# Order of the turned row, the first FFN pieces and the weight splits in an encoder block, with more dummy products

**Profiler page.** The page is one execution under the profiler, slowest core; times in us unless marked ns, Lnnn a source line. Parts: engine busy times, 40 slices in busy tenths (PEclk is TensorE's granted clock), DMA queues, the critical chain, the costliest instruction groups (busy, mean ns, idle before and its releaser), DMA issues.

```text
span 396.5 us, 4846 instructions; the slowest of 8 cores (391.5 to 396.5 us)
## 1 busy us (share of the span) xinstructions
PE 370.5 (93%) x1734; PEld 294.9 (74%) x1734; DVE 307.6 (78%) x353; ACT 248.9 (63%) x356; POOL 74.5 (19%) x68
## 2 busy tenths in 40 slices
PE   5599999999999989999998899998869999999994
PEld 5488878888888668876876687876747888788873
DVE  2657623846777986988789999999968999988993
ACT  1568433745556735654676897774857777677771
POOL 2187400000050761231445100000201000000001
PEclk9699999999999978999999999999969999999998
DMA  6999520740251882544738999999999999999921
GB/s 176 340 332 322 181 80 0 230 143 0 106 160 53 249 257 78 179 141 160 212 108 255 262 224 292 326 332 342 339 299 310 338 338 337 303 327 338 339 108 53
DMA packets 25544, 88.91 MB, mean 224 GB/s; under 512 B 2984, under 2 KB 3240, under 8 KB 25512
## 3 DMA queue, kind: packets, MB, share of 16 engines
q1 hardware_dynamic: 23616, 84.42, 66.4%
q10 hardware_dynamic: 1904, 4.18, 3.9%
HBM read 88.06 MB, written 0.52 MB: 223 GB/s over the span
## 4 chain that ended last, share of the span: by engine, by line
PE 53%; DVE 23%; ACT 9%; issue 7%; DMA 6%; SPq 0%; DVEq 0%; POOLq 0%; ACTq 0%; POOL 0%
DVE w_lo L966 12%; PE acc L1423 7%; PE acc L1417 7%; PE acc L1420 6%; PE acc L386 5%; PE acc L387 5%; PE acc L388 5%; DMA gate_bias<-in_b_branch 3%; ACT w_hi L743 3%; PE turn_ps L1489 3%; DMA raw<-in_weights 3%; PE wide L1400 2%; PE wide L1405 2%; PE wide L1399 2%; ACT fk L828 2%
## 5 line engine op out<-in xcount | busy, mean ns | idle before, releaser
L966 DVE TENSOR_TENSOR w_lo<-raw,w_hi 128x1024 fp32r<-128x1024 f32 x54 | 75.2, 1412 | 10.4 <-ACT w_hi L743 10.1
L966 DVE TENSOR_TENSOR w_lo<-raw_keys,w_hi 128x1024 fp32r<-128x1024 f32 x49 | 65.7, 1366 | 4.6 <-ACT w_hi L743 4.0
L743 ACT ACTIVATE w_hi<-raw 128x1024 fp32r<-128x1024 f32 x56 | 57.4, 1055 | 3.9 <-DMA raw<-in_weights 3.7
L743 ACT ACTIVATE w_hi<-raw_keys 128x1024 fp32r<-128x1024 f32 x50 | 51.2, 1053 | 0.7 <-PE acc L1423 0.6
L386 PE MATMUL acc<-w_hi,xg 128*128 128x512 f32 (+1 forms) x80 | 30.8, 385 | 7.2 <-DVE w_lo L966 7.2
L1237 POOL TENSOR_SCALAR stat<-stat 128x1 f32<-128x1 f32 x3 | 3.0, 989 | 159.7 <-ACT merged L960 91.1
L1296 POOL TENSOR_TENSOR prob<-prob,inv 128x1024 f32<-128x1024 f32 x11 | 20.8, 1893 | 56.1 <-DVE inv L1092 56.1
L387 PE MATMUL acc<-w_lo,xg 128*128 128x512 f32 (+1 forms) x80 | 30.5, 382 | 0.0
L388 PE MATMUL acc<-w_hi,xg 128*128 128x512 f32 (+1 forms) x80 | 30.5, 381 | 0.0
L966 DVE TENSOR_TENSOR w_lo<-raw_heads,w_hi 128x1024 fp32r<-128x1024 f32 x24 | 28.2, 1220 | 1.7 <-ACT w_hi L743 1.3
L1417 PE MATMUL acc<-w_hi,hT_hi 128*128 128x512 f32 x88 | 29.5, 417 | 0.0
(11 more groups left out here) (227 smaller groups left out, 848.1 us busy)
## 6 DMA issues: line engine op xcount, KB each, us to landing
raw<-in_weights SPq DMA_DIRECT2D x56, 512.0 KB, 8.9
raw_keys<-in_weights SPq DMA_DIRECT2D x50, 512.0 KB, 18.5
raw_heads<-in_weights SPq DMA_DIRECT2D x24, 512.0 KB, 19.1
raw_tail<-in_weights SPq DMA_DIRECT2D x10, 512.0 KB, 18.4
raw<-in_x_rows SPq DMA_DIRECT2D x8, 512.0 KB, 13.9
x_in<-in_x_blocks SPq DMA_DIRECT2D x6, 512.0 KB, 14.2
gate_bias<-in_b_branch ACTq DMA_DIRECT2D x6, 256.0 KB, 8.4
x_in<-in_x_blocks SPq DMA_DIRECT2D x4, 256.0 KB, 10.8
```

The lines of the kernel that those rows point to most:

```text
L743: act.activation(out, in_, ACT.Copy).then_inc(signal, 1)
L966: dve.tensor_tensor(out, whole, f32(high), ALU.subtract).then_inc(signal, 1)
```

**Old kernel.**

| what | before |
|---|---|
| time, median of 3 runs | 403.36 us |
| time of the profiled execution | 398.38 us |
| its span, slowest core | 396.5 us |
| spans of the eight cores | 391.5 to 396.5 us |
| mean granted TensorE clock of the eight cores | 0.97 to 0.979 |
| TensorE busy (share of the span) | 370.5 us (93%) |
| VectorE busy | 307.6 us (78%) |
| ScalarE busy | 248.9 us (63%) |
| moved by DMA | 88.91 MB, mean 224 GB/s |

**Reference program.**

```python
x = x + rmsnorm(merged @ w_out[l], g_mix_post[l])
h = rmsnorm(x, g_ffn_pre[l])
a, c = jnp.split(h @ w_ffn_in[l], 2, axis=-1)
x = x + rmsnorm((jax.nn.silu(a) * c) @ w_ffn_out[l], g_ffn_post[l])
```

**Change tried.** Both halves of x1 now come ahead of the turn of half one; one split is listed behind that turn; the first of the four pieces of FFN block 0 (which needs turn `x1_0` alone) comes between the two turns, with no refill of its own; the remaining held splits come behind turn `x1_1`. The row of dummy products at the step `residual` has 14 instead of 8.

```diff
-WARM_UP = (18, 8)
+WARM_UP = (18, 14)
...
         self.add("residual", ga, gb)
         for h in range(2):
             self.add("x1", h)
-            self.turn(f"x1_{h}")
+        self.turn("x1_0")
+        self.fill(lag=2)
+
+        keep_hidden = lambda j: lambda g, w: [("hidden", j, g, w)]
+        first, *others = self.pieces_of("ffn_in", ("ffn_in", 0), 4, keep_hidden(0))
+        self.put(first, lag=None)
+        self.turn("x1_1")
         self.fill(lag=0)
         self.add("x1_square")
-
-        keep_hidden = lambda j: lambda g, w: [("hidden", j, g, w)]
-        self.put_all(self.pieces_of("ffn_in", ("ffn_in", 0), 4, keep_hidden(0)))
+        self.put_all(others)
```

**Predicted.** TensorE was taken to bound the kernel at the seam and behind, weights next. Gains of 2.9 and 2.2 us (5.1) less 1.2 left 3.9: 398.4 to 394.5, plus half a microsecond, 395.0 us; range 391.5 to 401.0 us.

**After the run.** The edit hardly moved the run time (-0.47%).

The changed kernel takes 397.15 us (median of 20 runs), the kernel before 398.92 us (median of 20 runs on the same chip): a ratio of 0.9953, 95% interval 0.9931 to 0.9975, so 1.8 us less by the medians and 1.9 us by the ratio. Forecast were 395.0 us. The time lies in the range, but the gain is half of the 3.9 us of the sum. The ratios of this document compare fast runs alone and so aren't exactly the quotients of the medians beside them, and those from the chip of the first round of experiments, whose granted clock was low for long stretches in nearly every run (419.6 us for the kernel before), decide nothing.

What follows compares the result with a forecast made beforehand.

Steps and rivals of the forecast that it cites:

- the 3.9 us of the sum: Seam before the first FFN products: 5.1 us gained for the start of piece three, less 1.2 us, leaves 3.9 us.
- half a microsecond back for cores with late weights: Weight stream at the end: allowance for cores with less lead, raising the forecast from 394.5 to 395.0 us.
- Half two of x1 made ahead of the low part, first FFN product 2.9 us earlier.: VectorE at the seam: half two of x1 before the low part; piece one starts about 289.7, 2.9 us earlier.
- The second turn adds nothing.: TensorE at the seam: the second turn costs nothing extra, since it stood ahead of the products before as well.
- The clock stays at 1.00, worth 2.2 us.: First FFN pieces on TensorE: short idle stretches keep full clock; six pairs at 0.47 instead of 0.85 us, 2.2 us gained.
- The root of x1 comes late, minus 1.2 us.: ScalarE behind the seam: squares of x1 follow three splits, the first hidden piece waits for the root; 1.2 us lost.
- That leaves about 5 us, enough for the 3.9, though some cores may have less.: Last weights: landing near 380, first taken by ScalarE at 384.98; about 5 us of lead covers the 3.9 us gain.
- The strongest case for the other side: ScalarE splits and squares delay each other, clock falls at a later, longer stretch: 407 us; over 2% slower had 0.04.

Runs made afterwards that it cites:

- the first round of experiments: First timings on a low-clock chip: changed kernel with short loads 415.29 us, kernel before with them 420.59, with 14 dummies 419.28; changed kernel with 8 dummies 0.9976.

**Why the forecast of 3.9 us came out at 1.9 us.**

The kernel became 0.5% faster (397.15 against 398.92 us) because the first FFN product no longer waits for the second turn of the row (the transposition of its second half on TensorE). That the order does it, and not the longer row of dummy products, is shown: with the new order and the old 8 dummies the kernel took 0.9914 of the kernel before (0.9879 to 0.9950), with the old order and 14 dummies 0.9994 (0.9955 to 1.0032).

The forecast took 3.9 us off for the seam and gave half a microsecond back for cores with late weights. 3.9 us would be a ratio of 0.990; measured were 0.9953 (0.9931 to 0.9975). At the seam itself the gain was there. Two things made it smaller at the end: on four of eight cores the weights came late and took back 1.1 to 2.8 of 4.1 us, and on many cores the kernel before lost less to the clock than the one core that was read. A third is where the slowest core happened to stand when it reached the seam.

Step by step:

- **Half two of x1 made ahead of the low part, first FFN product 2.9 us earlier.** Right: 5.2 instead of 8.1 us behind the first dummy, on all eight cores of both profiles (5.23 to 5.25 and 8.04 to 8.10 us).
- **The second turn adds nothing.** Missed by 0.5 us: before, the turn lay ahead of the first product, and the 2.9 us had already counted it as gone; now it runs behind piece one, 0.55 us in TensorE's row (its weight loads begin at 291.89, those of the next piece at 292.44).
- **The clock stays at 1.00, worth 2.2 us.** Right that it stays, and right in size for the cores profiled before (seven at a mean clock of 0.72 from 286 to 298 us, now all at 1.00). In general this term was too large: in two further executions of the old order (with short loads, and with 14 dummies) eleven of sixteen cores had only half of that stretch (mean 0.86), so that the term is worth 1.1 us there, and one had none. The Trainium skill, page "TensorE: Matmul & The Clock Gate", section "Part 1: The HAM clock gate (the "warmup" mystery)", says that the array's clock is gated to half when it has been idle and that where the change falls differs from run to run; the traces agree, with the two lengths side by side in one execution.
- **The root of x1 comes late, minus 1.2 us.** Right in kind, too large: the SiLU of the first block waits 0.6 us for it, and the turn behind it 0.4 us. With 2.9 + 2.2 - 0.5 - 0.4 the seam is worth 4.2 us; measured were 4.1 us (100.0 to 95.9) on the four cores that keep it. As a sum for the seam 3.9 us was good, with one term too small and one too large.
- **"That leaves about 5 us, enough for the 3.9, though some cores may have less."** This is the step that failed: it takes the lead of the weights as enough. It was read from one core and from slices of 10 us. The trace has the last packet on that core at 381.0 us, 4.0 us ahead of the split that needs it, and on the others 2.2 to 8.1 us ahead; in the changed kernel four cores have 0.4 to 0.6 us left, and ScalarE waits there for the completion. Nor is the last piece the first to be late: the waits for DMA begin at 337 us on core 0 and at 346 us on core 3, when the lead of the stream is used up. A wait of ScalarE for a weight then reaches TensorE through the order of the list: the SiLU of a block stands behind the splits, and the last turn waits up to 2.3 us. The half microsecond allowed for this compares with 1.1 us over the mean of the eight cores (2.2 us on each of the four).

How much of the missing 2 us is the stream? With only half of each of the last 40 weight pieces loaded, on a chip where the changed kernel took 0.9938 of the kernel before (0.9911 to 0.9966), it took 0.9921 (0.9894 to 0.9947), and the kernel before with the same short loads 1.0012. All cores of the changed kernel then reached the last SiLU 95.9 us behind the first dummy, and no split waited for DMA, which shows the mechanism. The time shows 0.7 us of it, with intervals that overlap, on a chip where only two cores were held up. On the chip of the 20 runs the time of the profiled execution lost at most some 0.8 us: its slowest core, held up by 1.1 us, ended at 394.7 us, and a core that had waited for no weight ended at 393.9 us. Of the six held-up cores in the two profiles of the changed kernel five had come to the seam early (first dummy at 281.7 to 282.5 us) and weren't the slowest. So, as far as one trace and these medians can tell, the late weights are less than half of the missing 2 us.

The rest is of two kinds. One is the shorter half-clock stretch of some cores before: where it is short, there is 1.1 us less to win. The other lies ahead of the seam, where the change moves nothing: the slowest core comes to the seam earlier in one execution and later in the next (the last first dummy of the eight started at 284.1 to 287.3 us in seven profiles, whatever the kernel). From the profile before to the one after, the slowest core's span fell from 396.5 to 394.7 us: it took 3.1 us less from the first dummy to the last SiLU (100.1 to 97.0), but its first dummy came 0.9 us later (284.5 to 285.4), and what follows the last SiLU took 0.4 us longer (11.9 to 12.3; why is left open). Over the 20 runs of the changed kernel the slowest core was 2.95 us above the mean of the eight, over the runs of the other chip 2.0 us in the kernel before and 2.3 us in the changed one. How the 2 us divide among the three on the chip of the 20 runs stays open; short loads weren't timed there.

The strongest case for the other side (splits and squares in each other's way, a later stretch at half clock, 407 us) didn't come about: from the seam on the clock of the changed kernel holds at 1.00 on every core until past the last SiLU, and falls only at 387.5 to 392.0 us.

The six further dummies keep the clock up at the seam on all cores: with 14 none of 24 had a stretch at 0.50, with 8 seven of eight had one, and in an execution on another chip four of eight. A core without waits for weights has 1.3 to 2.1 us of that. In the time it can't be seen: with 8 dummies the ratio was 0.9914 (0.9879 to 0.9950), with 14 it was 0.9938 and 0.9953, on other chips, and the intervals overlap.

**What to carry to other kernels.**

Before a gain in one stage is added to the end, read the lead of the next limit on every core, as the time from landing to use over the whole of the following stage, and not from one core's last slice. The margin changes from one execution to the next, with the moment at which a core reaches the stage. Then ask which of the held-up cores is the slowest: only that one costs time. A stream with a share of 1.00 beside a TensorE without gaps is a second bound that waits a few microseconds behind the first. When a stalled instruction is moved forward in the order, go over what had stood ahead of it: that doesn't vanish but comes behind it, and counts again. And where a half-clock stretch is part of the sum, look at several cores, as its length differs between them.

**What the runs showed of the hardware.**

- With the same idle gaps of TensorE at the seam (1.9 and 2.9 us) some cores had twice the half-clock stretch of others in one execution of the kernel: a mean granted clock of 0.72 or of 0.86 from 286 to 298 us, that is 6.7 or 3.4 us at 0.50. In the new order with 8 dummies and gaps of 1.9 and 0.8 us it was there on seven of eight cores in one execution and on four of eight in another.
- With all eight cores streaming, each had 323 to 333 GB/s at a DMA share of 1.00 (changed kernel, 300 to 340 us; core 5 below). The Trainium skill, page "HBM Reference", section "Specifications (TRN2)", gives some 358 GB/s for each core when both of a pair stream; the trace stays 7 to 10% under that.

```profile
300.00:340.00 40.00, 39.83 (x176) 32.09 (x177) 36.95 (x40) 31.66 (x40) 0.00 (x0) 1.00 1.00 330
```

- One chip granted less than full clock for 100 us and more with TensorE fully busy: 0.81 over 24 to 180 us on core 7 of the changed kernel with short loads, though four cores of the same execution (2 to 5) had no such stretch (0.98 to 1.00 over the same time).

```profile
24.00:180.00 156.00, 156.00 (x681) 128.25 (x679) 93.46 (x118) 81.87 (x121) 36.79 (x38) 0.81 0.42 144
```
